# Router on unnormed rows, tiles 0 to 2 routed and gathered inside the output projection, expert blocks fetched by a table of token numbers

## The chip, the cores and the metric

One Trainium2 chip; the kernel runs on one core of it. The metric is the device time of one execution in microseconds (us), the median of several runs. Engines are called TensorE (PE; its weight loads PEld), VectorE (DVE), ScalarE (ACT), GpSimd (POOL) and SyncE (SP). SP, ACT and POOL issue the DMAs.

## The reference

One decoder layer over 512 tokens of width 1024, in float32. The mixer part ends in an output projection and a residual add. The second half is a hierarchical mixture of experts, and a final norm closes:

```python
x = x + mixer_sublayer(rmsnorm(x, norm1_g), ...)        # ends with  m @ w_o
h = rmsnorm(x, norm2_g)
grp_prob = softmax(h @ w_grp + b_grp)                   # 4 groups, the best one is taken
sel = (h @ w_exp + b_exp) of the 4 experts of that group
e_val, e_idx = top_k(sel, 2)                            # two experts for each token
e_w = softmax(e_val) * g_p
out = sum over 16 experts e of gate[:, e] * ((silu(h @ w1[e]) * (h @ w3[e])) @ w2[e])
return rmsnorm(x + out, final_g)
```

Each expert has w1 and w3 of 1024 x 512 and w2 of 512 x 1024.

## The kernel before

Every float32 matmul of weight is done as three fp32r matmuls (`three`, lines 1286 to 1290): an operand is split into a rounded part (`_hi`, ACT, line 511 for weights) and the rest (`_lo`, DVE, line 842 for weights). Weights come in chunks of 1 MB through six slots of `raw` (SP, `load`, line 284); SP reloads a slot when DVE has made the `_lo` of its last half. Each chunk gives two halves ("subs"), and four of these are kept split. The order of work is written out by hand as one instruction stream for each engine, tied by named semaphores; inside an engine everything runs in program order. `link` on DVE (a nested function of the vector block) waits for each small instruction to end before the next.

**The mixer** runs through the list `JOBS` (line 50). Its last job, `w_o1` (line 1364), makes the second half of the output projection tile by tile (a tile is 128 tokens): 24 matmuls of 512 columns for each of four tiles. While it runs, DVE adds the residual of the tile that is done (`x_mid`, line 1071), ACT squares it, takes the root (`root_of`), and DVE makes the normed rows `h2_nat[t]` (line 1076) and their rest `h2_lo` (line 1061).

**The router**, per tile: `turn_h2` (line 1323) transposes the normed rows in eight 128 x 128 pieces, ACT copies them to `h2_t`, and `route` (line 1333) multiplies them with the router weights of 20 columns. PE does `turn_h2(0)` behind the projection's tile 1, `route(0)` and `turn_h2(1)` behind tile 2, and all else behind tile 3. DVE then adds the bias for the four tiles together (line 1088) and finds group and experts in about 20 linked instructions (lines 1097 to 1114); PE makes the ranks of the tokens within their experts with 14 small fp16 matmuls (line 1428); DVE copies them (line 1120) and makes `one_hot` for the experts 0 and 1 (line 1126).

**Blocks.** Tokens are laid out in blocks of 128 slots for each expert, with up to seven extra blocks for experts with more than 128 tokens (none is needed with this input: the loops over them are not run). The blocks of the experts 0 and 1 are made on PE: `gather` (lines 1440 and 1441) multiplies the normed rows, split, with `one_hot` of 256 columns, 64 matmuls in all. The piece k of a row is `kth(rows, k)`: columns k, k + 8, k + 16 and so on, because w1 and w3 are loaded with eight neighbouring rows to a partition. ACT and DVE split the result (`sel_hi`, line 729, and `sel_lo`, line 1152), and the first matmul of expert 0 waits for `sel_lo`. DVE has three weight splits and the instructions for the positions between `one_hot` and `sel_lo`.

The other blocks go through HBM. `spread_dram` (23 x 128 rows of 4 KB) is filled early from x, so that slots without a token hold finite numbers. When the positions are known (`pos_known`, line 1172), POOL scatters the normed rows by eight indirect DMAs (line 454), waits until they have landed, and loads block 2 and 3 (line 462), later block e + 4 when block e + 2 has been turned.

**The expert loop** (`body` on each engine): PE does `turn_hid`, w1, `turn_block` of the block after (line 1449), w3 and w2 of the expert before, 17.7 us for each. Behind the last expert POOL fetches each token's two result rows (line 481), and DVE merges them (lines 1239 and 1267). The merge weights come from two Exp of ACT and 13 small DVE instructions (lines 1186 to 1197) between expert 0's first splits.

## Time and profile before

| | us |
|---|---|
| median of 3 runs | 824.58 (823.35 to 825.05) |
| the profiled execution | 824.98 |
| its span, first to last instruction | 823.4 |
| TensorE busy in the span | 774.8 |
| VectorE busy | 570.3 |
| ScalarE busy | 449.4 |
| GpSimd busy | 45.5 |

The span is what the views of the trace cover; times in them are microseconds from its start. Busy time of TensorE is the time in which a matmul runs by the records; matmuls overlap in their pipelines, so the distance of two starts tells more than the length of one. The granted clock of TensorE is shown as a share of 2.4 GHz: 1.00 is 2.4 GHz, 0.50 is 1.2 GHz. A wait in square brackets is the idle time before an instruction and what ended it.

### The profile page before, as it was taken

The page shows a single profiled execution, that of the slowest core. Times are in us where ns is not written, and L with a number is a line of the kernel's source. Part 1 is how long each engine was busy: PE and PEld are TensorE (multiplying, and loading weights), DVE is VectorE, ACT ScalarE, POOL GpSimd, SP SyncE. Part 2 cuts the span into 40 slices and gives each one's busy share as a digit, 9 for nine tenths or more (in the row PEclk, how much of TensorE's full clock was granted, in tenths as well). Part 3 has the DMA queues.
Part 4 walks back from the last instruction along what each step waited for, and adds up shares of the span by engine and source line. Part 5 has one row for each costly group of instructions (what it writes and reads, how often), then busy time and mean ns, then how long its engine had stood idle before and what let it go on. Part 6 is the DMA issues. An engine that isn't in the chain of part 4 may idle for free.

```text
span 823.4 us, 9755 instructions
## 1 busy us (share of the span) xinstructions
PE 774.8 (94%) x3515; PEld 646.1 (78%) x3515; DVE 570.3 (69%) x679; ACT 449.4 (55%) x534; POOL 45.5 (6%) x81
## 2 busy tenths in 40 slices
PE   3999999999999999999999969999999999999970
PEld 3888888888888888888888868788888888888850
DVE  5526456333569847398355555999999999999975
ACT  5321325232455444656133451888888888888842
POOL 4000100000000000000000003000000000000021
PEclk8899999999999999999999968999999999999995
DMA  9721699822331232413226107899999999999945
GB/s 314 254 64 65 230 353 303 301 103 85 120 103 52 87 116 79 154 51 133 87 91 252 52 0 275 324 417 416 411 418 405 417 419 418 413 418 377 377 156 205
DMA packets 51187, 191.71 MB, mean 233 GB/s; under 512 B 3529, under 2 KB 6209, under 8 KB 42705
## 3 DMA queue, kind: packets, MB, share of 16 engines
q1 hardware_dynamic: 43120, 148.65, 47.6%
q0 software_dynamic: 7936, 42.58, 14.2%
q8 instruction: 22, 0.36, 0.2%
q14 instruction: 13, 0.10, 0.0%
q10 hardware_dynamic: 96, 0.03, 0.0%
HBM read 176.56 MB, written 30.41 MB: 251 GB/s over the span
## 4 chain that ended last, share of the span: by engine, by line
PE 92%; DVE 3%; DMA 2%; issue 1%; ACT 1%; SPq 0%; POOL 0%; POOLq 0%; DVEq 0%
PE ps L1288 29%; PE ps L1289 29%; PE ps L1290 29%; PE ps L1449 2%; DMA raw<-in_w_in_dram 1%; PE ps L1333 1%; DVE w_lo L842 1%; PE ps L1440 1%; PE ps L1441 1%; PE ps L1457 1%; DMA raw<-expert_rows,pos_i 1%; DVE m L1267 0%; PE ps L1323 0%; DVE h_lo L891 0%; ACT w_hi L511 0%
## 5 line engine op out<-in xcount | busy, mean ns | idle before, releaser
L842 DVE TENSOR_TENSOR w_lo<-raw,w_hi 128x1024 fp32r<-128x1024 f32 (+1 forms) x275 | 328.6, 1220 | 188.3 <-ACT w_hi L511 181.0
L511 ACT ACTIVATE w_hi<-raw 128x1024 fp32r<-128x1024 f32 (+1 forms) x275 | 287.7, 1058 | 231.4 <-PE ps L1290 228.6
L1288 PE MATMUL ps<-w_hi,h_hi 128*128 128x512 f32 x448 | 178.1, 397 | 2.0 <-DVE h_lo L1167 1.4
L1288 PE MATMUL ps<-h_hi,w_hi 128*128 128x512 f32 x448 | 175.8, 392 | 2.7 <-DVE h_lo L891 2.7
L1289 PE MATMUL ps<-h_lo,w_hi 128*128 128x512 f32 x448 | 175.5, 392 | 0.0
L1290 PE MATMUL ps<-w_hi,h_lo 128*128 128x512 f32 x448 | 175.3, 391 | 0.0
L1290 PE MATMUL ps<-h_hi,w_lo 128*128 128x512 f32 x448 | 175.3, 391 | 0.0
L1289 PE MATMUL ps<-w_lo,h_hi 128*128 128x512 f32 x448 | 175.2, 391 | 0.0
L1288 PEld LDWEIGHTS ps<-h_hi,w_hi 128*128 128x128 f32 x448 | 84.8, 189 | 20.9 <-DVE h_lo L891 3.1
L1288 PEld LDWEIGHTS ps<-w_hi,h_hi 128*128 128x128 f32 x448 | 84.6, 189 | 19.1 <-DVE h_lo L1167 1.7
L1290 PEld LDWEIGHTS ps<-h_hi,w_lo 128*128 128x128 f32 x448 | 84.8, 189 | 17.8
L1290 PEld LDWEIGHTS ps<-w_hi,h_lo 128*128 128x128 f32 x448 | 84.5, 189 | 18.1
L1289 PEld LDWEIGHTS ps<-h_lo,w_hi 128*128 128x128 f32 x448 | 84.8, 189 | 17.6
L1289 PEld LDWEIGHTS ps<-w_lo,h_hi 128*128 128x128 f32 x448 | 84.6, 189 | 16.6
L1288 PE MATMUL ps<-y_hi,w_hi 128*128 128x512 f32 x148 | 57.7, 390 | 0.0
L1289 PE MATMUL ps<-y_lo,w_hi 128*128 128x512 f32 x148 | 57.6, 389 | 0.0
L1290 PE MATMUL ps<-y_hi,w_lo 128*128 128x512 f32 x148 | 57.6, 389 | 0.0
L1288 PEld LDWEIGHTS ps<-y_hi,w_hi 128*128 128x128 f32 x148 | 27.8, 188 | 6.1 <-issue 0.4
L1290 PEld LDWEIGHTS ps<-y_hi,w_lo 128*128 128x128 f32 x148 | 27.8, 188 | 5.8
L1289 PEld LDWEIGHTS ps<-y_lo,w_hi 128*128 128x128 f32 x148 | 27.8, 188 | 5.7
L1032 DVE RECIPROCAL ta<-ta 128x512 f32<-128x512 f32 x8 | 26.8, 3353 | 0.3
L445 POOL DMA_DIRECT2D tb<-in_norm_g_dram x1 | 0.6, 552 | 340.1 <-DVE m L992 340.1
(223 smaller groups left out, 588.4 us busy)
## 6 DMA issues: line engine op xcount, KB each, us to landing
raw<-in_moe_w_dram SPq DMA_DIRECT2D x96, 1024.0 KB, 7.9
raw<-in_w_in_dram SPq DMA_DIRECT2D x28, 1024.0 KB, 5.1
expert_rows<-tc POOLq DMA_DIRECT2D x15, 512.0 KB, 7.9
td<-spread_rows POOLq DMA_DIRECT2D x14, 512.0 KB, 8.0
raw<-in_w_b_out_dram SPq DMA_DIRECT2D x4, 1024.0 KB, 4.9
raw<-in_w_o_dram SPq DMA_DIRECT2D x4, 1024.0 KB, 5.4
m<-in_x_dram SPq DMA_DIRECT2D x4, 512.0 KB, 5.3
raw<-in_w_a_out_dram SPq DMA_DIRECT2D x2, 1024.0 KB, 25.3
```

What stands on the lines that cost most here:

```text
L445: pool.dma_start(norm2_row, norm2_g.partition_broadcast(P)).then_inc(s("norm_rows"), 16)
L511: nc.scalar.activation(w_hi[:, dst_slot, 0:cols_n, :], src, ACT.Copy).then_inc(hi_made, 1)
L842: V.tensor_tensor(w_lo[:, slot, 0:n, :], src, w_hi[:, slot, 0:n, :], SUB).then_inc(lo_made, 1)
L1032: link(V.reciprocal(ta[:, q, :], ta[:, q, :]))
L1288: T.matmul(o, a_hi, b_hi, start=start, stop=False)
L1289: T.matmul(o, a_hi, b_lo, start=False, stop=False)
L1290: return T.matmul(o, a_lo, b_hi, start=False, stop=stop)
L1333: ins = T.matmul(ps[:, bank(JOB["w_o1"], t), 0:20], h2_t[t % 2][:, k, :], w_r[:, k, :], start=(k == 0), stop=(k == KD - 1))
L1440: T.matmul(o, kth(rows_hi[:, t, :], 4 * h + k), one_hot[:, t, :], start=(t == 0), stop=False)
L1441: ins = T.matmul(o, kth(rows_lo[:, t, :], 4 * h + k), one_hot[:, t, :], start=False, stop=(t == TT - 1))
L1449: ins = T.transpose(block_bank(h)[:, k, :], kth(block_rows[h], k), ident[:, :])
L1457: ins = T.transpose(ps[:, 1, k * P:(k + 1) * P], hid[:, k * P:(k + 1) * P], ident[:, :])
```

## The change

1. The router multiplies the residual rows themselves, not the normed ones. `norm2_g` is multiplied into the router weights once (DVE, early), and the row's inverse root is a factor when the logits are read. `turn_h2` becomes `turn_mid`, which needs only `x_mid`. The root on ACT takes its mean and eps by itself, so DVE's `ms2` step goes.
2. PE does `turn_mid(1)`, `route(0)`, `turn_mid(2)`, `route(1)` behind the projection's tile 2 and `route(2)` within tile 3. DVE routes the tiles 0 to 2 together; tile 3 is routed alone with a shorter form (`choose`). Ranks, slots and gather are split in the same way: tiles 0 to 2 early, tile 3 late.
3. Experts 0 and 1 load w1 and w3 in the order in which a piece k is 128 neighbouring columns (`w1_first`, `w3_first`), and the gather reads its rows so.
4. DVE's weight splits 1 to 3 move behind `sel_lo(0)` and `sel_lo(1)`; positions, made in fewer instructions, and the rows of a table stand ahead of them.
5. `h2` is stored once to HBM (4 x 512 KB). Eight indirect DMAs write token numbers (4 bytes for each token and choice) into a table in HBM, which is read back once; each block is then fetched from the h2 rows by its column of the table, and slots without a token are skipped. The fills of `spread_dram` go.
6. The count of extra blocks moves ahead of the last expert's body on DVE, the merge weights behind it. SP waits for the four output stores by one semaphore.

The diff, cut to its core:

```diff
+    w1_first, w3_first = (w.rearrange("l e (k p) n -> (l e) p k n", p=P) for w in (moe_w1, moe_w3))
...
+    body(1, w1_first, w3_first)
+    with sp.Fori(2, NE - 1) as e:
...
+    pool.dma_start(h2_dram[NOBODY:NOBODY + 1, :], flat_x[0:1, :]).then_inc(s("cleared"), 16)
+    nc.gpsimd.memset(table[:, :], NOBODY).then_inc(s("pool_step"), 1)
+    nc.gpsimd.iota(tokens[:, :], pattern=[[P, TT]], base=0, channel_multiplier=1).then_inc(s("pool_step"), 1)
+    pool.wait_ge(s("pool_step"), 3)
+    pool.dma_start(table_dram.rearrange("(r b) o -> r (b o)", b=BLOCKS), table[:, :]).then_inc(s("cleared"), 16)
+    pool.wait_ge(s("cleared"), 16 * (2 + (SLOTS - NE * P + SEQ - 1) // SEQ))
...
+    for t in range(TT):
+        pool.wait_ge(s("h2"), t + 1)
+        pool.dma_start(h2_dram[t * P:(t + 1) * P, :], h2_nat[t]).then_inc(s("h2_stored"), 16)
+    pool.wait_ge(s("pool_step"), 4)
+    pool.wait_ge(s("table_row"), 1)
     for k in range(2):
         for t in range(TT):
-            nc.gpsimd.indirect_dma_start(out=spread_dram[:, :],
-                                         out_offset=bass.IndirectOffsetOnAxis(ap=pos_i[:, k, t:t + 1], axis=0),
-                                         in_=h2_nat[t], in_offset=None).then_inc(s("spread"), 16)
-    pool.wait_ge(s("spread"), 16 * 2 * TT)
-    pool.wait_ge(s("h2_turned"), TT)
+            nc.gpsimd.indirect_dma_start(out=table_dram[:, :],
+                                         out_offset=bass.IndirectOffsetOnAxis(ap=table_row[:, 1, k, t:t + 1], axis=0),
+                                         in_=tokens[:, t:t + 1], in_offset=None).then_inc(s("tabled"), 16)
+    pool.wait_ge(s("tabled"), 16 * 2 * TT)
+    pool.dma_start(table[:, :], table_dram.rearrange("(r b) o -> r (b o)", b=BLOCKS)).then_inc(s("table_in"), 16)
+    pool.wait_ge(s("h2_stored"), 16 * TT)
+    pool.wait_ge(s("h2_hi"), TT)
     pool.wait_ge(s("h2_lo"), TT)
...
+    pool.wait_ge(s("table_in"), 16)
+    def load_block(b, token_of):
+        nc.gpsimd.indirect_dma_start(out=block_rows[b % 2], out_offset=None, in_=h2_dram[:, :],
+                                     in_offset=bass.IndirectOffsetOnAxis(ap=token_of, axis=0),
+                                     bounds_check=SEQ - 1, oob_is_err=False).then_inc(s(f"block_in{b % 2}"), 16)
...
+    def root_of(t):
+        act.wait_ge(s("sq2"), t + 1)
+        nc.scalar.activation(stat[:, 2, t:t + 1], stat[:, 0, t:t + 1], ACT.Sqrt, scale=1.0 / D,
+                             bias=eps_col[:, :]).then_inc(s("root2"), 1)
...
     c0, i0 = MIX_CHUNKS, MIX_SUBS
+    square_of(0)
     root_of(0)
+    h2_hi(0)
+    square_of(1)
     root_of(1)
-    copy_h2_t(0)
-    h2_hi(0)
+    copy_x_t(0)
+    h2_hi(1)
+    square_of(2)
     root_of(2)
-    copy_h2_t(1)
-    h2_hi(1)
+    copy_x_t(1)
+    h2_hi(2)
+    copy_x_t(2)
+    for k in range(3):
+        moe_hi(i0, 0, c0, k)
+    square_of(3)
+    copy_x_t(3)
     root_of(3)
-    h2_hi(2)
-    copy_h2_t(2)
+    moe_hi(i0, 0, c0, 3)
     h2_hi(3)
-    copy_h2_t(3)
-    for k in range(4):
-        moe_hi(i0, 0, c0, k)
+    act.wait_ge(s("eps_made"), 1)
+    nc.scalar.activation(stat[:, 5, 1:2], eps_col[:, :], ACT.Exp).then_inc(s("exp_table"), 1)
...
+    g2 = cols[:, ROWS["norm2_g"]:ROWS["norm2_g"] + KD]
+    V.tensor_tensor(w_r[:, :, :], w_r[:, :, :], g2.unsqueeze(2).to_broadcast([P, KD, 20]), MUL).then_inc(s("w_r_scaled"), 1)
...
+    def logits_of(t):
+        dve.wait_ge(s("logits"), t + 1)
+        link(V.scalar_tensor_tensor(out=logit[:, t, :], in0=ps[:, bank(JOB["w_o1"], t), 0:20],
+                                    scalar=stat[:, 3, t:t + 1], in1=b_r[:, :], op0=MUL, op1=ADD))
...
+    def choose(t):
+        link(V.tensor_reduce(r1[:, 0, t:t + 1], lg[:, t, :], AX_X, ALU.max))
+        link(V.scalar_tensor_tensor(out=rt[:, 6, t, 0:NG], in0=lg[:, t, :], scalar=r1[:, 0, t:t + 1], in1=g_no[:, t, :],
+                                    op0=ALU.is_equal, op1=MUL))
+        link(V.tensor_reduce(r1[:, 1, t:t + 1], rt[:, 6, t, 0:NG], AX_X, ALU.min))
+        link(V.tensor_scalar(rt[:, 7, t, :], grp_of[:, t, :], r1[:, 1, t:t + 1], -BIG, ALU.not_equal, MUL))
+        link(V.tensor_tensor(rt[:, 8, t, :], rt[:, 7, t, :], eg[:, t, :], ADD))
...
+        V.scalar_tensor_tensor(out=routed16[:, t, :], in0=e_no[:, t, :], scalar=r1[:, 4, t:t + 1], in1=rt[:, 10, t, :],
+                               op0=ALU.is_equal, op1=ADD).then_inc(s("routed"), 1)
+        link(V.tensor_scalar(rt[:, 11, t, :], e_no[:, t, :], r1[:, 4, t:t + 1], None, ALU.is_equal))
...
+    def slots_of(ts, rows):
+        n, b = ts.stop - ts.start, (0 if ts.start == 0 else 1)
+        dve.wait_ge(s("ranked"), b + 1)
+        ins = V.tensor_copy(ranks[:, rows], ps[:, b, rows]).then_inc(s("rank_read"), 1)
+        dve.wait_ge(s("rank_read"), b + 1)
+        link(V.scalar_tensor_tensor(out=rt[:, 12, ts, 0:2], in0=rank[:, ts, 0:2], scalar=1.0, in1=routed16[:, ts, 0:2],
+                                    op0=ADD, op1=MUL))
+        link(V.tensor_scalar(slot_tab[:, :, ts].rearrange("p e t -> p t e"), rt[:, 12, ts, 0:2], -1.0, None, ADD))
+        V.tensor_tensor(one_hot[:, ts, :].rearrange("p t (c s) -> p t c s", s=P),
+                        slot_iota[:, :].unsqueeze(1).unsqueeze(1).to_broadcast([P, n, 2, P]),
+                        slot_tab[:, :, ts].rearrange("p c t -> p t c").unsqueeze(3).to_broadcast([P, n, 2, P]),
+                        ALU.is_equal).then_inc(s("slots"), 1)
...
+    x_mid(0)
+    inverse_root(0)
+    h2_of(0)
+    x_mid(1)
+    h2_lo(0)
+    inverse_root(1)
+    h2_of(1)
+    x_mid(2)
+    h2_lo(1)
+    logits_of(0)
+    inverse_root(2)
+    h2_of(2)
+    h2_lo(2)
+    logits_of(1)
+    logits_of(2)
+    choose_group(early)
+    choose_expert(early, 0)
+    choose_expert(early, 1)
+    V.tensor_tensor(routed16[:, early, :], rt[:, 10, early, :], rt[:, 11, early, :], ADD).then_inc(s("routed"), 1)
+    x_mid(3)
+    slots_of(early, slice(0, (TT - 1) * NE))
...
     moe_lo(i0, 0, c0, 0)
...
+    inverse_root(3)
+    h2_of(3)
+    logits_of(3)
+    choose(3)
+    h2_lo(3)
+    slots_of(late, slice((TT - 1) * NE, (TT + 1) * NE))
+    V.tensor_tensor(rt[:, 13, :, 0:NG], lg, wide(r1[:, 0, :], all_t, NG), SUB).then_inc(s("soft_base"), 1)
...
+    V.tensor_tensor(rt[:, 5, :, :], rc[:, 3, :, :], rank, ADD)
...
+    link(V.scalar_tensor_tensor(out=rt[:, 4, :, :], in0=rank, scalar=float(P),
+                                in1=cnt[:, 5, :].unsqueeze(1).to_broadcast([P, TT, NE]), op0=ALU.is_ge, op1=MUL))
+    link(V.tensor_tensor(rt[:, 4, :, :], rt[:, 4, :, :], rt[:, 5, :, :], ADD))
+    link(V.tensor_tensor(rt[:, 0:2, :, :], rt[:, 10:12, :, :], rt[:, 4:5, :, :].to_broadcast([P, 2, TT, NE]), MUL))
+    link(V.tensor_reduce(pos_rel[:, :, :], rt[:, 0:2, :, :], AX_X, ADD))
+    V.tensor_tensor(pos_i[:, 0, :], pos_rel[:, 0, :], pos_rel[:, 1, :], ALU.min).then_inc(s("pos_known"), 1)
+    V.tensor_tensor(pos_i[:, 1, :], pos_rel[:, 0, :], pos_rel[:, 1, :], ALU.max).then_inc(s("pos_known"), 1)
...
+    link(V.tensor_scalar(table_row[:, 0, :, :], pos_i[:, :, :], P - 1, 5, ALU.bitwise_and, ALU.logical_shift_left))
+    V.scalar_tensor_tensor(out=table_row[:, 1, :, :], in0=pos_i[:, :, :], scalar=7, in1=table_row[:, 0, :, :],
+                           op0=ALU.logical_shift_right, op1=ALU.bitwise_or).then_inc(s("table_row"), 1)
...
     sel_lo(0, 0)
+    moe_lo(i0, 0, c0, 1)
     sel_lo(1, 1)
-    link(V.tensor_tensor(xtra[:, :, :], cnt[0:1, 2, :].unsqueeze(1).to_broadcast([1, 8, NE]), xtra[:, :, :], ALU.is_le))
-    link(V.tensor_reduce(xtra_n[:, :], xtra[:, :, :], AX_X, ADD))
-    link(V.tensor_copy(xtra_i[:, 0:8], xtra_n[:, :]))
-    V.tensor_copy(xtra_i[:, 8:9], cnt[0:1, 2, NE - 1:NE]).then_inc(s("extras_known"), 1)
+    moe_lo(i0, 0, c0, 2)
+    moe_lo(i0, 0, c0, 3)
     c1, i1 = MIX_CHUNKS + 4, MIX_SUBS + 8
     for k in range(4, 8):
...
+                        if i == 0:
+                            route(2)
...
                 if t < TT - 1:
                     ins.then_inc(s("w_o_tile"), 1)
                 if t == 1:
-                    turn_h2(0)
+                    turn_mid(0)
                 elif t == 2:
+                    turn_mid(1)
                     route(0)
-                    turn_h2(1)
+                    turn_mid(2)
+                    route(1)
             sub[0] += 4
-            route(1)
-            turn_h2(2)
-            turn_h2(3)
-            route(2)
-            route(3)
+            ranks_of(range(TT - 1), 0, False)
+            turn_mid(3)
             continue
...
+    def gather(h, ts, n):
+        pe.wait_ge(s("slots"), n)
+        for t in ts:
+            pe.wait_ge(s("h2_hi"), t + 1)
+            for lo in range(2):
+                if lo:
+                    pe.wait_ge(s("h2_lo"), t + 1)
+                rows = rows_lo if lo else rows_hi
+                for k in range(4):
+                    c = slice((4 * h + k) * P, (4 * h + k + 1) * P)
+                    ins = T.matmul(half_bank(h)[:, k, :], rows[:, t, c], one_hot[:, t, :],
+                                   start=(t == 0 and not lo and k % 2 == 0), stop=(t == TT - 1 and bool(lo)),
+                                   skip_group_check=True)
+        if n == 2:
+            ins.then_inc(s("sel_got"), 1)
...
+    late = range(TT - 1, TT)
+    gather(0, range(1), 1)
+    route(3)
+    gather(0, range(1, TT - 1), 1)
+    gather(1, range(TT - 1), 1)
+    ranks_of(late, 1, True)
+    gather(0, late, 2)
+    gather(1, late, 2)
```

The indentation is cut by eight columns.

## Rows read from the trace of the kernel before

**Rows 1.** The page, section 1: busy us, share of the span, instructions, by engine.

```profile
PE 774.8 (94%) x3515; PEld 646.1 (78%) x3515; DVE 570.3 (69%) x679; ACT 449.4 (55%) x534; POOL 45.5 (6%) x81
```

**Rows 2.** Table of stretches: stretch, length, busy us and instructions by engine, clock, DMA.

```profile
480.00:490.00 10.00, 8.34 (x40) 8.22 (x40) 5.00 (x14) 7.15 (x8) 0.00 (x0) 0.50 0.00 0
...
496.00:500.00 4.00, 4.00 (x17) 4.00 (x18) 3.90 (x7) 0.00 (x0) 0.00 (x0) 0.50 0.42 111
...
500.00:504.00 4.00, 4.00 (x19) 4.00 (x18) 2.80 (x14) 0.07 (x1) 0.44 (x1) 0.93 0.97 397
...
690.00:707.70 17.70, 17.70 (x86) 14.79 (x85) 16.64 (x16) 15.18 (x17) 1.06 (x2) 1.00 1.02 411
```

**Rows 3.** Timeline of TensorE, 467 to 531: start, length, line, what, count, wait.

```profile
467.63 1.86 PE L1333 MATMUL ps<-w_r,tc 128*128 128x20 f32 x16
...
470.21 0.48 PE L1288 MATMUL ps<-w_hi,h_hi 128*128 128x512 f32 x1
...
475.54 0.39 PE L1290 MATMUL ps<-w_hi,h_lo 128*128 128x512 f32 x1
...
481.48 6.86 PE L1333 MATMUL ps<-w_r,tc 128*128 128x20 f32 x32
...
495.92 0.61 PE L1440 MATMUL ps<-h_hi,y_hi 128*128 128x256 f32 x1 [2.11 <-DVE h_hi L1126]
...
511.41 0.39 PE L1288 MATMUL ps<-w_hi,h_hi 128*128 128x512 f32 x1
...
530.11 1.04 PE L1449 MATMUL ps<-ident,td 128*128 128x128 f32 x8
```

**Rows 4.** Weight loads of gather and router, by line: ns min/median/max, first and last start.

```profile
L1441 PEld LDWEIGHTS ps<-h_hi,y_lo x32: 337/337/341, 496.1 to 511.0; 128*128 128x128 f32 x32
...
L1333 PEld LDWEIGHTS ps<-w_r,tc x64: 187/262/337, 467.4 to 487.9; 128*128 128x128 f32 x64
```

**Rows 5.** Timeline of VectorE: router, positions, last expert, tail.

```profile
475.96 0.69 DVE L1071 TENSOR_TENSOR m<-m,ps 128x512 f32<-128x512 f32 x1 [2.25 <-PE ps L1290]
...
488.37 0.18 DVE L1088 TENSOR_TENSOR sg<-ps,b_r 128x20 f32<-128x20 f32 x1 [3.16 <-PE ps L1333]
...
493.85 0.24 DVE L1120 COPY sg<-ps 128x80 f32<-128x80 f32 x1 [0.48 <-PE ps L1428]
...
494.64 1.23 DVE L1126 TENSOR_TENSOR h_hi<-slot_iota,sg 128x1024 fp32r<-128x1024 f32 x1
...
499.40 0.38 DVE L1134 SCALAR_TENSOR_TENSOR cnt<-sg,cnt 128x16 f32<-128x16 f32 x2
...
503.10 0.17 DVE L1172 CAST pos_i<-pos_two 128x8 int32<-128x8 f32 x1
...
785.95 4.63 DVE L842 TENSOR_TENSOR w_lo<-raw,w_hi 128x1024 fp32r<-128x1024 f32 x4 [0.99 <-ACT w_hi L511]
...
808.69 1.28 DVE L1267 SCALAR_TENSOR_TENSOR m<-raw,r,m 128x1024 f32<-128x1024 f32 x1 [8.58 <-DMA raw<-expert_rows,pos_i]
```

**Rows 6.** Timeline of ScalarE: one copy of 1024 columns.

```profile
503.93 1.03 ACT L729 ACTIVATE h_hi<-ps 128x1024 fp32r<-128x1024 f32 x1 [10.22 <-PE ps L1441]
```

**Rows 7.** Timeline of GpSimd: first and last scatter, first fetch of the tail.

```profile
503.56 1.04 POOL L454 DMA_INDIRECT spread_rows<-td,pos_i  x1 [62.85 <-DVE pos_i L1172]
...
512.45 0.95 POOL L454 DMA_INDIRECT spread_rows<-ta,pos_i  x1 [0.30 <-issue]
...
788.99 1.33 POOL L481 DMA_INDIRECT raw<-expert_rows,pos_i  x1 [3.19 <-DVE w_lo L842]
```

**Rows 8.** DMA issues of the span: queue, count, KB each, median us to landing.

```profile
td<-spread_rows POOLq DMA_DIRECT2D x14, 512.0 KB, 8.0
...
raw<-in_pool_w_dram SPq DMA_DIRECT2D x1, 256.0 KB, 2.9
...
spread_rows<-ta,pos_i POOLq DMA_INDIRECT x4, 4.4
...
w_r<-in_router_grp_w_dram POOLq DMA_DIRECT2D x1, 16.0 KB, 6.7
```

More of the change, by code:

```diff
@@ L163, in trunk @@
         block_rows = [flat["td"][:, 0:D], flat["td"][:, D:2 * D]]
-        h2_t = [flat["tc"][:, i * D:(i + 1) * D].rearrange("p (k s) -> p k s", s=P) for i in range(2)]
+        x_t = [flat["tc"][:, i * D:(i + 1) * D].rearrange("p (k s) -> p k s", s=P) for i in range(2)]
         hid = flat["tb"][:, 0:DE]
@@ L179, in trunk @@
         ranks = sg[:, 3, P:P + (TT + 1) * NE]
+        rank, count = ranks[:, 0:TT * NE].rearrange("p (t e) -> p t e", e=NE), ranks[:, TT * NE:(TT + 1) * NE]
+        e_no, grp_of, g_no = rc[:, 0, :, :], rc[:, 1, :, :], rc[:, 2, :, 0:NG]
         rows_hi = y_hi[:, :, :].rearrange("p (t a) s -> p t (a s)", t=TT)
@@ L389, in _ @@
                 sp.wait_ge(s("final_rows"), t + 1)
-                sp.dma_start(out_rows[t], y_got[t][0]).then_inc(s(f"stored{t}"), 16)
-            for t in range(TT):
-                sp.wait_ge(s(f"stored{t}"), 16)
+                sp.dma_start(out_rows[t], y_got[t][0]).then_inc(s("stored"), 16)
+            sp.wait_ge(s("stored"), 16 * TT)
         @block.gpsimd
@@ L1057, in _, with x_mid @@
                     dve.sem_inc(dve_read, 1)
-            def h2_lo(t):
-                dve.wait_ge(s("h2_hi"), t + 1)
-                V.tensor_tensor(rows_lo[:, t, :], h2_nat[t], rows_hi[:, t, :], SUB).then_inc(s("h2_lo"), 1)
-            j = JOB["w_o1"]
-            dve.wait_ge(s("norm_rows"), 32)
-            for t in range(TT):
+            def x_mid(t):
                 if t < TT - 1:
@@ L1123, in _, with h2_lo @@
[L1123 to L1129 removed]
+            def h2_lo(t):
+                dve.wait_ge(s("h2_hi"), t + 1)
+                V.tensor_tensor(rows_lo[:, t, :], h2_nat[t], rows_hi[:, t, :], SUB).then_inc(s("h2_lo"), 1)
@@ new lines, in _ @@
+            c0, i0 = MIX_CHUNKS, MIX_SUBS
+            early, late = slice(0, TT - 1), slice(TT - 1, TT)
+            dve.wait_ge(s("norm_rows"), 32)
+            all_t = slice(0, TT)
+            x_mid(0)
[12 more added lines that the diff above has]
+            logits_of(1)
@@ L1313, in sub_ready, with turn_mid @@
                 pe.wait_ge(lo_made, i + 1)
-            def turn_h2(t):
-                pe.wait_ge(s("h2"), t + 1)
+            def turn_mid(t):
+                pe.wait_ge(s("x_mid"), t + 1)
                 if t == 0:
```

246 lines of the change are left out of this document (110 added, 136 removed).

## The prediction

> **What bounds the kernel now.** I read the page's busy times first, then the table of stretches, then the timelines of the engines around the one place where TensorE is not full. TensorE (PE) is busy for 94% of the span [rows 1]. In the stretch of one expert it is busy for all of 17.70 us, at the full clock of 2.4 GHz, while VectorE (DVE) is busy for 16.64 us, ScalarE for 15.18 us and the DMA engines all the time at 411 GB/s [rows 2]. So the mixer and the expert loop are bound by PE, and nothing of the change shortens them. What can be shortened lies between the last matmul of the output projection, which ends at 475.54 + 0.23 = 475.8, and the first matmul of expert 0 at 511.41 [rows 3]: 35.6 us in which PE does 48 router matmul instructions, 16 transposes, 14 rank matmuls and 64 gather matmuls, with waits between them. Its granted clock is 0.50, that is 1.2 GHz, from 480 to 500, behind transposes, router matmuls and a wait, and it is back at 2.4 GHz soon after 500, with gather matmuls before [rows 2]. The 32 router instructions at 481.48 take 6.86 us there, against 1.86 us for 16 at 467.63 [rows 3]: 0.21 us each against 0.106 us.
>
> I sum against the profiled execution's own time, 824.98 us, 0.4 us above the median of the runs (824.58).
>
> **Step 1: the end of the projection moves later.** Before, the first three tiles' matmuls have two transposes and one router pass between them; route(0) and turn_h2(1) together take 470.21 - 467.63 = 2.58 us, so a router pass is 1.7 and a transpose of a tile 0.88 [rows 3]. After, one more transpose (0.9) and two more router passes (3.4) stand ahead of the projection's end, and I add 0.3 for a copy of ScalarE (1.03 us each [rows 6]) that PE meets. The projection ends at 475.8 + 4.6 = 480.4. This is work moved, not added.
>
> **Step 2: tiles 0 to 2 are chosen under matmuls.** The last logits of tile 2 are ready 18 projection matmuls before that end (0.23 us each, from 24 in 470.21 to 475.77 [rows 3]): 480.4 - 4.1 = 476.3. From the logits to the copied ranks the old chain takes 493.85 - 488.37 = 5.5 us, 0.6 of it the rank matmuls [rows 5]. After, the choice is ready at 481.2, 0.8 us after the projection has ended, x_mid(3) (0.69 us [rows 5]) is queued behind it on DVE and ends at 481.9, and the last transpose waits for that. Ranks to one-hot took 493.85 to 494.64 + 1.23 = 2.0 us [rows 5], a quarter of the one-hot less is 1.7: slots for three tiles at 483.6.
>
> **Step 3: the gather with contiguous weights.** The 64 gather matmuls take 511.41 - 495.92 = 15.5 us, 0.242 us each [rows 3], the same at either clock [rows 2]. Their weight load takes 337 ns or more throughout, while the contiguous load of the router takes 187 ns at its fastest, at the full clock, and 337 only at its slowest, at half clock [rows 4]; the old gather picks every eighth element of a row, the new one 128 neighbours. A contiguous 256-column matmul is not in the trace. From below, 0.106 us (the router's); from above, 0.242 us as now. I take 0.12 at 2.4 GHz, half of the 0.23 for 512 columns, and 0.214 at 1.2 GHz, the router's pitch there. The Trainium skill, page "TensorE: Matmul & The Clock Gate", section "LDWEIGHTS (loading the stationary operand)", puts a weight load at its number of columns divided by 1.2 and makes nothing of their distance; by it the pitch would not fall with the stride, and the sum below would be 2 to 3 us smaller. The two durations of the trace decide for the stride.
>
> **Step 4: how PE runs from there.** I take the clock's levels in the same order as before: 2.4 GHz behind the projection, 1.2 GHz once only transposes, a wait and router matmuls have followed, and 2.4 GHz again after 4.5 us of gather matmuls, as between 495.92 and some 500.4 [rows 2, 3]. So gather(tile 0) 483.6 to 484.6 at full clock; route(3), 16 x 0.214, to 488.0; then 40 gather matmuls, 21 at 0.214 and 19 at 0.12, 6.8 us, to 494.8. Beside it DVE makes the logits of tile 3, its choice (15 short linked instructions; the old chain has 21 in 4.8 us, so 3.1) at 491.1 and h2_lo(3); PE is the later one. Rank matmuls 0.6, ranks to one-hot for one tile 1.1: 496.5. The last 16 gather matmuls, 1.9 us, then lie under DVE.
>
> **Step 5: DVE's positions come ahead of the split.** DVE now does 17 linked instructions for positions and table rows before sel_lo(0). The 18 old ones ran from 499.40 to 503.27, 0.215 each [rows 5]: 3.6 us, table rows known at 500.1. sel_lo(0), 1.23 us like the one-hot [rows 5], lets PE start expert 0 at 501.4, 10.0 us earlier than 511.41. Of that 0.8 is lost: three weight splits (1.2 us each) that DVE did under the old gather now stand between and behind the two sel_lo, and the fourth reaches PE late. Left: 9.2 us.
>
> **Step 6: block 2 by the table.** Before, from the positions: eight scatters at a pitch of (512.45 - 503.56) / 7 = 1.27 us [rows 7], landing, one load. After, from 500.1: eight table writes of the same form, the last issued 0.3 + 7 x 1.27 = 9.2 us later, their landing, the table's read, the fetch and its landing. PE needs block 2 when before it was needed at 530.11, which is 18.7 us after expert 0's start [rows 3], plus the 0.8: at 520.9. That leaves 11.3 us for three landings, with 0.3 for the steps between them. None is in the trace in this size. Write: 2.9 to 6.7 us, I take 4.4 (old scatter); table read: 2.9 to 6.7, I take 2.9; fetch: 4.4 to 8.0, I take 4.4, as on average half of its slots hold a token (2 x 512 choices over 16 blocks of 128) [rows 8]. Sum 11.7: a wait of 0.4 us. With the low ends there is none; with the high ends, 21.4, it is 10.1 us.
>
> **Costs of nothing.** The dropped fills of spread_rows ran under full PE; nothing waits for them. The stores of h2 (4 x 512 KB, issued by 486) fall in a stretch where the DMA engines carry 0 GB/s [rows 2]. The extra row of norm2_g delays SP's second chunk by one POOL issue, needed over 8 us after it lands. The router weights' scaling is one small DVE instruction under full PE. The 2 KB runs of the first two experts' weights land early: four are in before this stage. The merge weights, moved behind the last expert (13 short instructions, 2.8 us), hide in DVE's wait of 8.58 us [rows 5]; without it they would cost 2.8. The count of extra blocks (0.9 us on DVE) is hidden by the 1.06 us that DVE has to spare per expert [rows 2]. The fetches have no more to move than the loads had, and PE, not DMA, sets the loop.
>
> **Sum.** 10.0 - 0.8 - 0.4 = 8.8 us: 824.98 - 8.8 = 816.2, and set against the median of the runs 815.8 us.
>
> **Rivals.** (a) The early part stays at 1.2 GHz or the gather keeps its pitch. All 40 at 0.214 to 0.242 cost 1.8 to 2.9 us more, the last eight that ScalarE waits for stay hidden by DVE: 817.6 to 818.7. For it: the clock did not rise in 8.3 us of router and transposes [rows 2]; against it: it rose in the gather. (b) The other way, no fall of the clock at all: 484.6 + 1.7 + 4.8 = 491.1, but DVE's choice at 489.5 and h2_lo(3) hold back little, so 3.7 us more gain: 812.1. (c) A wait for block 2 of 1 to 5 us: 816.4 to 820.4. (d) Slower: the table's chain. It has two more small landings than the old one. At the high ends PE waits 10.1 us at the transpose of block 2, and if its clock falls in that wait, another 4.5 us at half clock, as in the gather, cost 2.2: 824.6 - 9.2 + 10.1 + 2.2 = 827.7. It turns from gain to loss where the three landings exceed 11.3 + 9.2 - 2.2 = 18.3 us. For it: small loads at the start took 6.7 [rows 8]; against: those ran beside a full DMA load, these do not. (e) The fetch by list keeps POOL for 0.95 us each time instead of 0.53 (two instructions in 1.06 [rows 2, 7]), while DVE has 17.70 - 16.64 = 1.06 us to spare per expert. If DVE stood still for the longest such instruction, 1.33 us [rows 7], 13 times, 0.3 us each would come through: 3.5 us, 819.3. A rule bears on it: "SBUF — State Buffer" of the Trainium skill, "Who interferes with whom", lets a DVE instruction with two SBUF inputs and a GpSimd one that reads SBUF exclude each other, and the splits w_lo are of this kind. In the trace, four splits that ran beside the POOL instruction at 788.99 took 4.63 us, 1.16 each, as elsewhere [rows 5, 7]. (f) The change doesn't do what it says: tiles 0 to 2 are not ready in time, because their choice stands behind the projection's end and PE only changes the order of its waits. Even then step 3's stride gives 64 x 0.1 = 6 us, less the 0.8 and 0.4 of steps 5 and 6: 820.
>
> **Chances.** Forecast 0.40, (a) 0.16, (b) 0.08, (c) 0.15, (d) 0.09, (e) 0.06, (f) 0.06. Its own range is 813.5 to 818. The range for 8 in 10 takes in (a), (c), (e), (f) and half of (b): 812 to 822. This kernel can't be told from unchanged within 0.2%, 1.6 us: faster is all but (d) and the ends of (c) and (f), 0.86; the same 0.05; slower 0.09.
>
> **What would show it.** Right: the projection ends near 480.4; weight loads of the gather near 190 ns at full clock and a pitch near 0.12; first matmul of expert 0 near 501.4; block 2 waited for by under 1 us; 17.7 us per expert as before; the tail the same. Wrong: a wait of PE over 3 us before the third expert's transposes, DVE idle shrinking to nothing in the loop, or a gather pitch of 0.24.

## The result: slower by 0.4%, and the profile after

The changed kernel takes 827.36 us (median of 20 runs, 820.77 to 832.63) against 824.11 us for the kernel before beside it (20 runs, 820.13 to 825.60). The ratio is 1.0041, with a 95% interval of 1.0025 to 1.0056: slower by 0.4%. I had forecast 815.8 us, 812 to 822, with a chance of 0.86 for faster and 0.09 for slower. The prediction was wrong, in sign and in size, and the time lies outside its range.

TensorE (PE) is not slower in the page's sums; VectorE (DVE) and GpSimd (POOL) are busy for 1.9 and 18.3 us more. These are rows of the page's section 1 and of the table of stretches after (stretch, length, busy us and instructions of each engine, granted clock, DMA share, GB/s):

```profile
PE 769.0 (93%) x3515; PEld 638.0 (77%) x3515; DVE 572.2 (69%) x692; ACT 450.8 (55%) x535; POOL 63.8 (8%) x85
...
472.00:476.00 4.00, 4.00 (x18) 3.43 (x17) 1.37 (x2) 2.28 (x3) 0.53 (x1) 0.57 0.32 131
...
476.00:520.00 44.00, 34.89 (x209) 29.06 (x208) 37.09 (x85) 26.05 (x31) 11.99 (x11) 1.00 0.45 149
...
506.00:516.00 10.00, 8.65 (x39) 6.73 (x39) 7.08 (x8) 7.95 (x9) 4.13 (x5) 1.00 0.88 286
...
522.00:532.00 10.00, 3.32 (x12) 3.06 (x13) 0.28 (x1) 1.02 (x1) 1.08 (x2) 0.50 0.53 219
...
690.00:707.70 17.70, 17.70 (x85) 14.79 (x84) 16.63 (x16) 15.17 (x17) 2.17 (x2) 1.00 1.00 393
```

PE is busy for 5.8 us less than before [rows 1], and one expert takes 17.70 us as before [rows 2]. What is new is a hole: PE is busy for 3.32 of the 10 us from 522 to 532, at a clock of 0.50 (1.2 GHz). PE's timeline shows what it waits for (start, length, line, what, count, and in brackets the idle time before it and what ended it):

```profile
475.20 2.14 PE L1423 MATMUL ps<-w_r,tc 128*128 128x20 f32 x16
...
482.75 1.09 PE L1414 MATMUL ps<-ident,m 128*128 128x128 f32 x8 [0.29 <-DVE m L1106]
...
488.05 0.64 PE L1540 MATMUL ps<-h_hi,y_hi 128*128 128x256 f32 x4
488.53 0.64 PE L1540 MATMUL ps<-h_hi,y_lo 128*128 128x256 f32 x4
...
497.93 0.50 PE L1379 MATMUL ps<-w_hi,h_hi 128*128 128x512 f32 x1 [2.36 <-DVE h_lo L1245]
...
528.68 1.94 PE L1551 MATMUL ps<-ident,td 128*128 128x128 f32 x8 [11.14 <-DMA td<-h_rows,table]
...
548.86 1.04 PE L1551 MATMUL ps<-ident,td 128*128 128x128 f32 x8
```

Expert 0 is early: its first matmul is at 497.93, against 511.41 [rows 3], a gain of 13.5 us. The transposes of block 2, the third expert's rows, would have been due 11.14 us before 528.68, at 517.54; the block is fetched by the table, and it lands at 528.6. From there to the transposes of block 3 it takes 548.86 - 528.68 = 20.18 us instead of 17.7: 2.5 us at half clock. Before, it is 547.83 - 530.11 [rows 3] = 17.72 us:

```profile
547.83 1.05 PE L1449 MATMUL ps<-ident,td 128*128 128x128 f32 x8
```

Block 3's transposes end up 548.86 - 547.83 = 1.0 us later than before: 13.5 gained, 0.9 lost at weight splits, 11.1 waited and 2.5 lost to the clock. The span is 825.2 against 823.4 us, 1.8 us longer; about 1 us of that is lost in the last expert, where PE's clock is 0.83 from 780 to 800 against 0.91 before and its last matmul starts at 802.35 against 800.28. The timeline of GpSimd (POOL) shows the chain that was late, behind the table rows of DVE:

```profile
496.57 0.17 DVE L1240 SCALAR_TENSOR_TENSOR table_row<-pos_i,table_row 128x8 int32<-128x8 int32 x1
...
497.57 1.06 POOL L468 DMA_INDIRECT slot_tokens<-tokens,table_row  x1 [10.01 <-DVE table_row L1240]
...
500.25 1.87 POOL L468 DMA_INDIRECT slot_tokens<-tokens,table_row  x1 [0.30 <-issue]
...
509.50 0.97 POOL L468 DMA_INDIRECT slot_tokens<-tokens,table_row  x1 [0.30 <-issue]
514.20 0.58 POOL L472 DMA_DIRECT2D table<-slot_tokens  x1 [3.74 <-DMA slot_tokens<-tokens,table_row]
519.88 1.28 POOL L481 DMA_INDIRECT td<-h_rows,table  x1 [5.10 <-DMA table<-slot_tokens]
```

From the issue of the last write (509.50) to the issue of the table's read it is 4.7 us, from there to the fetch 5.7, and from there to the landing 8.7: 19.1 us in all, from a last write that is itself issued 11.9 us after the first.

### The profile page after: what moved, and what is told of

The parts are those of the page before. It is cut to its first block, busy times and chain, and to the rows that moved or that the text cites. A ratio compares the mean times of both kernels' runs of the same rounds, so it can differ in the third digit from the quotient of the medians.

```text
span 825.2 us, 9769 instructions
## 1 busy us (share of the span) xinstructions
PE 769.0 (93%) x3515; PEld 638.0 (77%) x3515; DVE 572.2 (69%) x692; ACT 450.8 (55%) x535; POOL 63.8 (8%) x85
## 4 chain that ended last, share of the span: by engine, by line
PE 89%; DMA 4%; DVE 3%; issue 2%; POOL 1%; ACT 1%; SPq 0%; POOLq 0%; DVEq 0%
PE ps L1379 28%; PE ps L1381 28%; PE ps L1380 28%; PE ps L1551 2%; DMA raw<-in_w_in_dram 1%; POOL slot_tokens L468 1%; DMA td<-h_rows,table 1%; PE ps L1423 1%; DVE w_lo L878 1%; PE ps L1559 1%; PE ps L1540 1%; DMA raw<-expert_rows,pos_i 1%; DMA table<-slot_tokens 1%; DVE m L1358 0%; PE ps L1414 0%
## 5 line engine op out<-in xcount | busy, mean ns | idle before, releaser
L1379 PE MATMUL ps<-w_hi,h_hi 128*128 128x512 f32 x448 | 180.2, 402 | 4.8 <-DVE h_lo L1245 2.4
```

The costliest lines, as they stand in the source:

```text
L1379: T.matmul(o, a_hi, b_hi, start=start, stop=False)
```

## The experiments

All times are medians; each ratio is to the kernel before in the same batch (824.1 to 824.6 us; 822.5 in the last one). The moment at which the mixer ends differs by some us between profiled executions, in part because the granted clock within the projection does: it is 1.00 from 466 to 484 in the trace of run 1, 0.57 from 472 to 476 in that of the changed kernel and 0.50 from 472 to 480 in that of run 4. So I count within a trace from the last transposes of the projection (L1414 after, at 482.75) or from the table rows. The traces of runs 3, 7 and 9 are of executions of 831.5, 835.8 and 834.5 us, 2 to 4 us above the medians of their runs. The first theory, "the chain", was that block 2's landing alone takes the gain. Against it stood the ones that the gain had never been there, and that the lost clock or the old way through spread rows would have done as well.

**1. Blocks 2 and 3 fetched early, from a ready list.** They hold other tokens than the router's; the table still serves all later blocks.

```
+            pool.wait_ge(s("h2_lo"), TT)
+            load_block(2, tokens[:, 2:3])
+            load_block(3, tokens[:, 3:4])
             pool.wait_ge(s("table_row"), 1)
...
-            load_block(2, table[:, 2:3])
-            load_block(3, table[:, 3:4])
```

> Blocks 2 and 3 are fetched by a list that is ready (token numbers of tiles 2 and 3), as soon as the h2 rows are stored, ahead of the table writes; they hold other tokens than the experts 2 and 3 want. All else, the table too, is as in the changed kernel. Theory T (the table's chain of eight writes, read and fetch makes PE wait 11.1 us for block 2, and the clock falls in that wait): the wait goes and with it the 2.5 us of half clock (20.18 us between the transposes of block 2 and 3 instead of 17.72): 827.4 - 11.1 - 2.5 = 813.8 us. Rival R (the earlier start of expert 0 can't be kept, as weights or another engine come late in the loop): 820 us or more, with the wait moved to a weight split.

Measured: 812.81 us (6 runs), ratio 0.9875 (0.9849 to 0.9900), 1.0 us below what was expected. Its PE timeline has no wait left at block 2, and the next block's transposes are 17.71 us later:

```profile
514.65 1.04 PE L1554 MATMUL ps<-ident,td 128*128 128x128 f32 x8
532.36 1.04 PE L1554 MATMUL ps<-ident,td 128*128 128x128 f32 x8
```

So the gain of steps 1 to 5 is there in full: 827.36 - 812.81 = 14.6 us stand behind this one landing, 11.1 of wait, 2.5 of clock, and 1 us within what the medians scatter.

**2. The same block turned later.** In the first expert's body the transposes of block 2 stand behind the w2 product instead of ahead of it.

```
-                turn_block(e + 1, 0 if odd else 1, loads)
+                if not first:
+                    turn_block(e + 1, 0 if odd else 1, loads)
...
+                if first:
+                    turn_block(e + 1, 0 if odd else 1, loads)
```

> PE turns block 2 behind w2 of expert 0 instead of between w1 and w3 of expert 1; ScalarE and VectorE split it behind the first halves of expert 2's w1. Result as the reference. Theory T: PE needs block 2 some 10.9 us later (48 matmuls at 0.227), so 0.2 us of the wait is left, the clock stays up, and about 2 us are new, in which the first matmul of expert 2 waits for the split of block 2 (1.0 and 1.2 us, less the transposes of hid): 827.4 - 11.1 - 2.5 + 0.2 + 2 = 816 us. Rival R: 820 or more.

Measured: 817.62 us (6 runs), ratio 0.9920 (0.9893 to 0.9948), 1.6 us above what was expected. The order of PE's work is a cure of its own. What is left of the wait is 0.58 us for the block and 2.24 for its split:

```profile
528.93 1.13 PE L1557 MATMUL ps<-ident,td 128*128 128x128 f32 x8 [0.58 <-DMA td<-h_rows,table]
532.74 0.49 PE L1385 MATMUL ps<-w_hi,h_hi 128*128 128x512 f32 x1 [2.24 <-DVE h_lo L1252]
```

**3. The changed kernel with the old way to the blocks:** eight scatters of full rows to spread_rows, and plain loads, as before.

```
-                    nc.gpsimd.indirect_dma_start(out=table_dram[:, :],
...
-                                                 in_=tokens[:, t:t + 1], in_offset=None).then_inc(s("tabled"), 16)
+                    nc.gpsimd.indirect_dma_start(out=spread_dram[:, :],
...
+                                                 in_=h2_nat[t], in_offset=None).then_inc(s("spread"), 16)
...
-            load_block(2, table[:, 2:3])
+            load_block(2)
```

> The changed kernel with the blocks fetched as before: full rows scattered to spread_rows by eight indirect DMAs once positions are known, then direct loads; early routing and the contiguous gather stay. Theory T: positions at 496.7, eight scatters 9.2 to 12 us, landing 4.8, load 8.0: block 2 at 519 to 522 against a need at 517.5, so 1.5 to 5 us of wait are left: 818 to 821 us. Rival R: as the changed kernel, 826 to 828 us.

Measured: 827.99 us (8 runs), ratio 1.0052 (1.0032 to 1.0073). This expectation missed, and it changed the theory: the way with one landing less is as late as the table. Its POOL and PE timelines (the scatters are issued from 500.69 on):

```profile
512.52 0.95 POOL L463 DMA_INDIRECT spread_rows<-ta,pos_i  x1 [0.30 <-issue]
524.94 1.12 POOL L471 DMA_DIRECT2D td<-spread_rows  x2 [11.46 <-DMA spread_rows<-ta,pos_i]
...
533.27 1.94 PE L1533 MATMUL ps<-ident,td 128*128 128x128 f32 x8 [12.65 <-DMA td<-spread_rows]
```

From the first issue to block 2 it is 533.27 - 500.69 = 32.6 us here and 528.68 - 497.57 = 31.1 us by the table. (In this trace the clock is 0.50 from 488 to 492, in the early gather, and expert 0 starts at 500.98, 3 us later than in the changed kernel's, though PE's order up to there is the same.)

From the last scatter's issue to the load it is 524.94 - 512.52 = 12.4 us. In the kernel before, the last scatter was issued at 512.45 [rows 7], and the load followed after 5.1 us:

```profile
517.52 1.14 POOL L462 DMA_DIRECT2D td<-spread_rows  x2 [4.11 <-DMA spread_rows<-ta,pos_i]
```

The same scatters land later here: something beside them has changed.

**4. The wait filled with 40 matmuls** of 512 columns, whose results nobody uses.

```
+                if first:
+                    for _ in range(40):
+                        T.matmul(ps[:, 4, :], y_hi[:, 0, 0:P], y_hi[:, 1, :], start=True, stop=True)
```

> The changed kernel with 40 matmuls of 512 columns into a free bank ahead of the transposes of block 2 (9.1 us of the 11.1 us wait); their result is not used. If the fall of the clock in the wait costs what the stretch behind it shows: 20.18 us from block 2 to block 3 become 17.7, and the time 827.4 - 2.5 = 824.9 us. If the stretch is long for another reason: 827.4 us or more.

Measured: 824.19 us (12 runs), ratio 0.9995 (0.9978 to 1.0013). The block is waited for still (9.23 us of these matmuls and 1.25 of waiting), but from block 2 to block 3 it takes 547.74 - 529.91 = 17.83 us instead of 20.18. The clock's part is 827.4 - 824.2 = 3.2 us by the medians, 2.4 by the rows.

```profile
519.43 9.23 PE L1637 MATMUL ps<-y_hi 128*128 128x512 f32 x40
529.91 1.13 PE L1551 MATMUL ps<-ident,td 128*128 128x128 f32 x8 [1.25 <-DMA td<-h_rows,table]
```

Two causes were open now for the 19.1 us of landings and 11.9 of issues. P: VectorE (DVE) works on weight splits from 500.06 to 506.95 with two operands from SBUF, and it is then that three of the eight writes keep POOL for 1.87 to 1.96 us instead of 0.97. Q: the loads of weights, 1 MB each, now fall into the chain's stretch.

**5. Cause P: six splits with their second operand from PSUM.** The low parts of these six are not the reference's.

```
-            moe_lo(i0, 0, c0, 2)
-            moe_lo(i0, 0, c0, 3)
...
+                V.tensor_tensor(w_lo[:, (i0 + k) % SUB_SLOTS, 0:2, :],
+                                raw[:, c % RAW_SLOTS, 2 * (k % 2):2 * (k % 2) + 2, :], ps[:, 6:8, :], SUB).then_inc(lo_made, 1)
```

> Six weight splits of expert 0 (halves 2 to 7), which run beside the table writes, take their second operand from PSUM instead of from w_hi; same size, so the low parts of these weights are not the reference's. In the changed kernel three of eight table writes took 1.87 to 1.96 us on POOL while DVE ran these splits back to back, the others 0.97 to 1.06. Theory P (a DVE instruction with two SBUF operands keeps POOL's indirect DMA from its indices): all eight take about 1.0 us, the last is issued 9.2 us after the first instead of 11.9, block 2 lands 2.7 us earlier and the wait falls from 11.1 to about 8.4 us: 824.5 to 825 us. Rival (POOL is slow for another reason, as memory traffic): the three stay at 1.9 us, 827 us.

Measured: 827.09 us (10 runs), ratio 1.0015 (0.9988 to 1.0042). The splits are as long as before (six in 6.87 us, 1.15 each), and all eight issues of writes take 0.96 to 1.06 us:

```profile
506.37 0.97 POOL L468 DMA_INDIRECT slot_tokens<-tokens,table_row  x1 [0.30 <-issue]
512.75 0.58 POOL L472 DMA_DIRECT2D table<-slot_tokens  x1 [5.41 <-DMA slot_tokens<-tokens,table_row]
519.04 1.92 POOL L481 DMA_INDIRECT td<-h_rows,table  x1 [5.70 <-DMA table<-slot_tokens]
```

P is shown, and it is not what costs: the last write is issued 9.0 us after the first instead of 11.9, but then lands in 6.4 us instead of 4.7, the read in 6.3 instead of 5.7, and PE still waits for 10.47 us. The time hasn't moved, against 824.5 to 825 us expected. The Trainium skill, page "SBUF — State Buffer", section "Who interferes with whom", has GpSimd use the second pair of DVE's SBUF ports, as an exclusive lock. The rows agree, with POOL as the one that waits: 0.97 against 1.87 to 1.96 us beside splits with two SBUF operands, and DVE no slower. Not every issue beside such a split is longer: the first write of the changed kernel, issued at 497.57, takes 1.06 us, though one split starts at 497.79.

**6. Cause Q: SP holds back its loads** from w3 of expert 1 on, until block 2 is in.

```
+                    if i == 2 and isinstance(e, int):
+                        sp.wait_ge(s("block_in0"), 16)
                     up_chunk(c1 + i, turn, w, e, i % 2)
```

> SP waits for block 2 before it loads w3 of expert 1, so that no weight load runs beside the table's chain. Slower on purpose; only the chain's landings are read. In the changed kernel they are 4.7 us for the last write, 5.7 for the read, 8.7 for the fetch. Theory Q (they are long since 1 MB loads fill the same DMA engines): write and read fall to 3 us or less and the fetch to 5 or less, block 2 lands 7 us or more sooner after the table rows are known. Rival (small transfers to and from HBM take this long anyway): as before within 1 us each.

Measured, in one run: 824.87 us. The DMA issues from 496 to 530 (queue, count, KB each, median us to landing), and PE:

```profile
raw<-in_moe_w_dram SPq DMA_DIRECT2D x7, 1024.0 KB, 13.0
slot_tokens<-tokens,table_row POOLq DMA_INDIRECT x8, 2.2
td<-h_rows,table POOLq DMA_INDIRECT x3, 5.0
table<-slot_tokens POOLq DMA_DIRECT2D x1, 16.0 KB, 1.9
...
517.82 1.13 PE L1553 MATMUL ps<-ident,td 128*128 128x128 f32 x8 [0.67 <-DMA td<-h_rows,table]
527.62 0.77 PE L1381 MATMUL ps<-w_hi,h_hi 128*128 128x512 f32 x1 [8.67 <-DVE w_lo L880]
```

Q is shown. The same transfers take in the changed kernel 5.5 us (writes), 4.8 (read) and 8.4 (fetch):

```profile
slot_tokens<-tokens,table_row POOLq DMA_INDIRECT x8, 5.5
td<-h_rows,table POOLq DMA_INDIRECT x2, 8.4
table<-slot_tokens POOLq DMA_DIRECT2D x1, 16.0 KB, 4.8
```

Alone they take 2.2, 1.9 and 5.0, as expected, and PE waits 0.67 us for block 2. It then waits 8.67 us for weights, since what was held back now comes late. The Trainium skill, page "DMA: Bandwidth & Descriptors", section "Anatomy of one DMA — SWDGE (gpsimd) path", gives a transfer that GpSimd issues a fixed part of about 2.0 us. The small ones agree with it in this stretch without loads (2.2 and 1.9), and none does beside them.

**7. The changed kernel with the gather's old stride,** and the first two experts' weights laid out to match.

```
-                    ins = T.matmul(half_bank(h)[:, k, :], rows[:, t, c], one_hot[:, t, :],
+                    ins = T.matmul(half_bank(h)[:, k, :], kth(rows[:, t, :], 4 * h + k), one_hot[:, t, :],
```

> The changed kernel with part 3 undone: experts 0 and 1 load w1 and w3 as the other experts, and the gather reads every eighth column. Theory G (the stride of the weight operand costs half of the gather): the pitch goes from 0.12 back to 0.24 us, the early 40 gather matmuls take 4.8 us longer, and with them ranks, positions, table and block 2 come later: 832 us, weight loads at 337 ns. Rival (the pitch fell with the clock): gather pitch stays 0.12 at full clock, 827 us.

Measured: 832.55 us (5 runs), ratio 1.0082 (1.0055 to 1.0108). A weight load takes 338 ns (median), a matmul 0.24 us at either clock, and from the projection's last transposes to expert 0 it is 507.48 - 486.00 = 21.5 us instead of 15.2. With the stride back, 6.3 us of the 13.5 are gone (0.4 of them as the router pass of tile 3 meets a lower clock, 2.22 us instead of 1.86), of which 832.55 - 827.36 = 5.2 reach the time, as the landing is later too and PE waits 9.08 us. The weights of expert 1 come here in the old layout, and the three landings still take 4.8, 4.3 and 9.7 us: the shorter runs of the new layout are not what makes them long.

**8. The lists of blocks 2 and 3 made on PE,** from one-hot matrices of experts 2 and 3 and the token numbers, in 16 matmuls of one column behind the gather; both blocks are fetched by them, ahead of the table's writes.

```
+            for b in range(2):
+                for t in range(TT):
+                    ins = T.matmul(ps[:, 2, b:b + 1], one_hot2[:, t, b * P:(b + 1) * P], tokens32[:, t:t + 1],
+                                   start=(t == 0), stop=(t == TT - 1))
...
+            V.tensor_copy(slot_token[:, :], ps[:, 2, 0:2]).then_inc(s("pos_known"), 1)
...
+            load_block(2, slot_token[:, 0:1])
+            load_block(3, slot_token[:, 1:2])
             pool.wait_ge(s("table_row"), 1)
```

> The token lists of blocks 2 and 3 are made without the table: DVE makes one_hot for experts 2 and 3 as well (1024 columns in two parts, 1.4 us), PE multiplies it with the token numbers (8 small products), and POOL fetches both blocks before it writes the table, which serves from block 4 on. Result as the reference. Theory T: no wait for block 2 and the clock stays up; DVE and PE add 0.5 to 1.5 us ahead of expert 0: 813.5 to 815 us, below the turn behind w2 (817.6). Rival: the longer DVE part and the fetches cost more than 3 us: 817 or more.

Measured: 816.09 us (5 runs), ratio 0.9882 (0.9858 to 0.9906), 1.1 us above the range expected. It beats both kernels, by 1.2% and 1.4%. The matmuls take 1.84 us; expert 0 starts 16.3 us after the projection's last transposes instead of 15.2, and no wait is left at block 2:

```profile
497.81 1.84 PE L1646 MATMUL ps<-tokens,tc 128*128 128x1 f32 x16
...
521.84 1.04 PE L1565 MATMUL ps<-ident,td 128*128 128x128 f32 x8
539.55 1.04 PE L1565 MATMUL ps<-ident,td 128*128 128x128 f32 x8
```

**9. The kernel before with the stride alone removed:** contiguous gather and the matching layout of w1 and w3 for experts 0 and 1, and nothing else of the change.

```
-                        T.matmul(o, kth(rows_hi[:, t, :], 4 * h + k), one_hot[:, t, :], start=(t == 0), stop=False)
+                        T.matmul(o, rows_hi[:, t, (4 * h + k) * P:(4 * h + k + 1) * P], one_hot[:, t, :], start=(t == 0), stop=False)
```

> The kernel before with the gather's contiguous weights alone (and the two first experts' w1 and w3 loaded to match): router, choice, scatters and block loads as before. Theory (the need and the landing): the gather's 64 matmuls start where they did and cost 21 x 0.214 + 43 x 0.12 = 9.7 us instead of 15.5; the position chain ends at 503.3 in the profile before, so expert 0 starts near 506, some 5 us earlier. The scatters still start near 503.6, so block 2 can't land sooner; it was needed at 530.11 and is now needed near 525. If landings are as before (4.8 and 8 us) it lands near 526: a wait of about 1 us, 820 to 821 us. If the loads that now run earlier lengthen the landings to the 11 and 8 us of the kernel through spread rows, it lands near 533: a wait of 8 us and a fall of the clock, 825 to 827 us. Rival (block 2 has slack enough): no wait, 819 to 819.5 us.

Measured: 832.28 us (6 runs), ratio 1.0097 (1.0066 to 1.0129). An edit that takes 6 us of work from PE, with no table in it, makes the kernel 8 to 10 us slower (8.0 by the ratio, 9.8 by the medians), more than the upper case of the expectation. Rows of its timelines of PE and POOL:

```profile
536.36 1.95 PE L1451 MATMUL ps<-ident,td 128*128 128x128 f32 x8 [12.18 <-DMA td<-spread_rows]
...
508.55 3.17 POOL L456 DMA_INDIRECT spread_rows<-td,pos_i  x1 [0.30 <-issue]
...
514.54 0.95 POOL L456 DMA_INDIRECT spread_rows<-ta,pos_i  x1 [0.30 <-issue]
528.41 1.14 POOL L464 DMA_DIRECT2D td<-spread_rows  x2 [12.92 <-DMA spread_rows<-ta,pos_i]
```

Expert 0 starts at 505.27, 6.1 us earlier than at 511.41 [rows 3], one scatter takes 3.17 us beside four splits (508.55 to 513.36 on DVE), the last one is followed by the load only 13.9 us after its issue, and block 2 comes 12.18 us late; 2.1 us more go to the clock (block 3 is turned at 556.18, 19.8 us later instead of 17.7). 12.2 + 2.1 - 6.1 = 8.2 us up to block 3. The whole span is 9.6 us longer (833.0 against 823.4), so 1.4 us come later in the trace, and their cause is open. The table of stretches of the kernel before, and then the one of this kernel:

```profile
516.00:520.00 4.00, 4.00 (x19) 3.34 (x18) 3.80 (x7) 3.67 (x4) 1.14 (x2) 1.00 0.30 96
```

```profile
516.00:520.00 4.00, 2.59 (x13) 1.74 (x12) 3.52 (x4) 2.40 (x3) 0.00 (x0) 1.00 1.00 397
```

Before, the DMA engines have a lull of 96 GB/s just where the scatters have landed and the load of block 2 starts. What the two queues moved shows more. Queue 0 is POOL's (in the kernel before it moves all that is moved from 508 to 512, when only scatters are under way), queue 1 is SP's; packets, MB and share from 504 to 516, before and then here:

```profile
q0 software_dynamic: 1102, 4.06, 85.9%
q1 hardware_dynamic: 18, 0.07, 1.3%
```

```profile
q0 software_dynamic: 576, 2.10, 43.7%
q1 hardware_dynamic: 395, 1.28, 40.2%
```

So the scatters of the kernel before had the DMA engines all but to themselves: SP, which waits for DVE's split of a weight to free a buffer, waits 17.1 us there and issues nothing between 504 and 516. In this run its longest such wait in the stretch is 11.2 us, and it issues a load between 508 and 512 and one between 512 and 516. The scatters have moved half as much by 516, and from 516 to 520 they are still under way (1.06 MB of queue 0 beside 0.53 MB of queue 1).

**10. The changed kernel with a smaller holding:** SP waits only with the two w2 loads of expert 0, until the table has been read.

```
+                if isinstance(e, int):
+                    sp.wait_ge(s("table_in"), 16)
                 for i in range(2):
                     down_chunk(c1 + 4 + i, turn, e - 1, i)
```

> The changed kernel, SP holding back only the two w2 loads of expert 0 (and what follows them in its queue) until the table has been read. Theory (loads of 1 MB lengthen the small transfers): part of the contention goes. The wait of TensorE before block 2 falls from 11.1 us to between 5 and 8, the w2 chunks come in time or 1 to 3 us late: 820 to 824 us. If nothing of the landing times changes: 827, with w2 late on top up to 829.

Measured: 822.63 us (12 runs), ratio 0.9994 (0.9971 to 1.0017), 4.7 us below the changed kernel by the medians of two batches, 3.9 by the two ratios. The last write (issued at 509.00) and the read land sooner; the fetch doesn't, as the held loads start with it:

```profile
511.41 0.59 POOL L474 DMA_DIRECT2D table<-slot_tokens  x1 [1.45 <-DMA slot_tokens<-tokens,table_row]
515.47 1.79 POOL L483 DMA_INDIRECT td<-h_rows,table  x1 [3.47 <-DMA table<-slot_tokens]
...
524.04 1.94 PE L1553 MATMUL ps<-ident,td 128*128 128x128 f32 x8 [6.98 <-DMA td<-h_rows,table]
```

2.4, 4.1 and 8.6 us instead of 4.7, 5.7 and 8.7: 4.1 us less, and the wait is 4.2 us less.

## Why the prediction was wrong

- **Steps 1 and 2** held to within 1 us: router pass 2 (its last matmul at 477.3, then 18 projection matmuls of 0.23) puts the projection's end near 481.4, forecast 480.4; slots at 483.25 + 0.96 = 484.2, forecast 483.6. The clock, not a copy of ScalarE, took the 1 us: it was 0.57 from 472 to 476, and six projection matmuls there start 0.43 us apart instead of 0.23, 1.4 us in all.
- **Step 3** held: pitch (488.53 - 488.05) / 4 = 0.12 us at the full clock, weight loads of 192 ns (median of 64). Run 7 gives the other side: with the stride alone put back, 338 ns and 0.24 us. The Trainium skill, page "TensorE: Matmul & The Clock Gate", section "LDWEIGHTS (loading the stationary operand)", takes a weight load's time from its number of columns, the same in both; by it, 128 columns are estimated at 107 ns. The rows show 192 and 338, so the measurement decides.
- **Step 4** missed, to the good: the clock stayed at 1.00 from 476 to 520, rival (b)'s case, at 0.08, after it had fallen within the projection, where the step had it at 1.00. This is not fixed by the order of PE's work: with the same order, run 3's trace has 0.50 in the early gather. The choice of tile 3 was mis-sized: 15 of 21 instructions in 4.8 us are 3.4 us, not 3.1, and it took 3.6 (487.21 to 490.83). It costs nothing, as DVE then waits 0.20 us for PE.
- **Step 5** came out early by 3.5 us, in the main for the same reason: first matmul of expert 0 at 497.93, forecast 501.4. The lost 0.8 in weight splits was 0.9.
- **Step 6 failed,** in two terms, and both were read from a stretch with another neighbour. The writes, from the table rows to the last issue: 9.2 us forecast, from the scatters' pitch of 1.27 [rows 7]; measured 509.50 - 496.74 = 12.8. In the kernel before DVE was nearly idle beside the scatters (1.2 us of work from 504 to 508, none from 508 to 512); in the changed kernel it splits weights beside the writes. The landings with the steps between them: 11.7 + 0.3 = 12.0 us forecast, 19.1 measured. The two misses, 3.6 and 7.1 us, make a wait of 11.1 us out of the 0.4 forecast (the table rows and the need both came 3.4 us early, which cancels). 4.4 was the scatters' landing [rows 8], with next to no weight load beside it (run 9); 2.9 was the low end of small loads. My high ends, 21.4, were nearer, and I set them aside because the landings would not run beside a full DMA load. They did: 286 GB/s from 506 to 516.
- **Underneath** lies an assumption that no step named: that starting expert 0 earlier moves only PE. It moves the release of the weight buffers, so the loads of SP, into the chain that block 2 hangs on. Run 9 is the clean case: the need some 6 us earlier, the load of block 2 issued at 528.41 instead of 517.52.
- **Rival (d)** is what happened, at a chance of 0.09: a wait of 11.1 (10.1 forecast), 2.5 us of clock (2.2), a time of 827.4 (827.7). Its argument against itself was the wrong sentence above. That the total comes within 0.3 us is in part luck: its landings were 21.4 us, and 19.1 were measured, while the writes took 3.6 us more, expert 0 started 3.5 us earlier, and the 1 us lost in the last expert is in none of its terms.
- **Rival (e)** has no price: 17.70 us per expert, DVE 16.63 busy, while POOL's two instructions take 2.17 us instead of 1.06. **(a)** and **(f)** did not occur; what (f) leaves as a gain, 4.8 us for the stride alone, run 9 speaks against: in the kernel before, the stride alone makes it slower. **Costs of nothing:** the loop (17.70 us) and the tail (22.8 us from PE's last matmul to the end, 23.1 before) are as forecast, so the merge weights, the extra blocks' count and the fetches in the loop cost nothing that shows there; the others were not measured one by one.

Not tried is a version with both the later turn of run 2 and the lists of run 8, and one that delays only the transfers of weights beside the three landings without owing them afterwards. That run 10's remaining 8.6 us of the fetch are all due to the released loads is likely by run 6 (5.0 without them), and not shown separately. Run 6 is one execution; its landings are read from that trace alone.
